# Two column groups of 64 in place of four of 32 in the gathered products of the last two stages

## The chip, the core and the metric

The kernel runs on one core of a Trainium2 chip. The metric is the device time of one execution in microseconds (us). Before the change the median of three runs was 2387.02 us (2375.99 to 2387.16). The numbers of the profile come from one profiled execution with a span of 2382.7 us.

Five engines work side by side, each on its own queue in order: TensorE (PE, with the weight loads shown as PEld), VectorE (DVE), ScalarE (ACT), GpSimd (POOL) and SyncE (SP). They meet at semaphores. Sixteen DMA engines move data between the device memory (HBM) and the on-chip memory.

## The reference

Two transformer-like blocks of width 1024 over 512 tokens. The end of the second block is what matters here: a product-key retrieval of single-neuron experts.

```python
def block(xb):                       # 128 tokens at a time, four blocks
    q = (xb @ w_query).reshape(TOKEN_BLOCK, P_HEADS, 2, P_HALF)
    s = jnp.einsum('thpk,hpnk->thpn', q, sub_keys)
    ...                              # top 16 per head: eidx [128, 8, 16], gates g
    u = u_tab[eidx]
    act = gelu(einsum('td,thkd->thk', xb, u))
    return jnp.einsum('thk,thkd->td', g * act, v_tab[eidx])
```

Each token picks 8 x 16 = 128 of 16384 experts. For each of them a row of `u_tab` and a row of `v_tab` (1024 floats, 4 KB) is needed. The output of a token is the weighted sum of its 128 rows of `v_tab`. After that comes the residual sum and a last norm.

## The kernel before, in words

The last part runs in six stages, `STAGES = (("U", 0), ("V", 0), ("U", 1), ("V", 1), ("V", 2), ("V", 3))`. The number is the block of 128 tokens. A stage has 128 gathers.

- In a U stage gather k takes, for each of the 128 tokens, the row of `u_tab` of its expert k, and VectorE forms the dot products. For blocks 2 and 3 there are no U stages: TensorE multiplies all of `u_tab` (in a transposed copy, `ucols`, 128 panels) with those tokens in the `dense` products (L1112), which run beside the two U stages, and the `ext` steps (L1125, L1139, with ScalarE and VectorE) pick the chosen values out of them beside the V stages 0, 1 and the first steps of ("V", 2).
- In a V stage one gather belongs to one token: its 128 rows of `v_tab` land on the 128 partitions, 0.524 MB. Gather k of the stage has m = k // 4 and j = k % 4 and belongs to token 32 j + m. The weighted sum of the rows over the partitions is a product on TensorE, with the token's 128 weights as the stationary operand.

The products of a V stage (L1166 to L1179) are written so that a token's result lands in its own row of PSUM. The stationary operand has 32 columns, cut out of a window: 64 columns of zeros with the token's weights in column 32. The cut starts at 32 - m, so that the weights stand in column m and all others are zero. The product goes to partitions 32 j to 32 j + 31, which is column group j of the array; four groups can be at work at a time. All 32 steps m accumulate in the same two PSUM banks (`PS[0]` for the first 512 of the 1024 output columns, `PS[1]` for the other half). A step has eight products: half 0 with j = 0 to 3, then half 1 with j = 0 to 3. In the trace each of these products of 32-bit floats is two weight loads and two matmuls (2048 matmul records for 1024 products).

The windows lie in `win` (1024 columns, two window pairs). ScalarE fills them: `windows(t, s)` (L2582 to L2590) copies the weights of the eight tokens of steps 2 s and 2 s + 1 (mark `wn`). It waits until product 8 s - 9 of the stage is done, for then the pair before the last is free. GpSimd sets `win` to zero once (L2682).

Gathers are issued by GpSimd (L2693 to L2719) in order, into 36 slots at this stage. A gather into a slot waits for the product that read the slot last (mark `vm`). TensorE waits for each gather's own semaphore before the first product that reads it. The first product of a stage waits for VectorE to have read the stage before (mark `y`, L2077). VectorE's `finish` (L2073 to L2087) then forms the residual sum and the mean square, GpSimd the root, VectorE the output, and SyncE writes it.

`rowb` holds, in columns 0 to 1023 and 2048 to 3071, the transposed tokens of blocks 2 and 3 (`h2T`), which the dense products read as their moving operand. The last dense products are beside steps 0 to 2 of ("V", 1). Columns 1024 to 2047 hold the gain of the last norm.

Of the kernel before, what the change touches and what calls it, by code (L numbers as in the profile page):

```python
# [50 lines left out]
NJ = 128  # L51
# [88 lines left out]
def build(nc, packs, rows, brows, x, meta, W, skT, ucols, utab, vtab, out):  # L140
    ctx = ExitStack()
    with ctx:
# [13 lines left out]
        rowb = sb("rowb", NROW)  # L156
        mod = sb("mod", 16)
        sm = sb("small", 640)
        PS = [ctx.enter_context(nc.psum_tensor(f"ps{i}", [128, 512], F32)) for i in range(8)]
# [149 lines left out]
        dn = sm[:, 160:164]  # L309
# [41 lines left out]
        eidf = dead("rot", 128)  # L351
        jk2 = dead("cos", 1024)
        win = dead("wmask", 1024)
        left = [A2b[:, 0:128], A2b[:, 128:256]]
        junk = [jk2[:, 0:512].bitcast(BF16), jk2[:, 512:1024].bitcast(BF16), A2b[:, 512:1024].bitcast(BF16)]
        cand, jm = (A2b[:, 512:640], A2b[:, 256:384]), (A2b[:, 512:1024], jk2[:, 512:1024])
# [16 lines left out]
        gs, comes = [], []  # L373
# [12 lines left out]
        for n in range(len(STAGES) * NB):  # L386
            free = [i for i in range(NG) if comes[i] == n] + free
            i = free.pop(0)
# [8 lines left out]
        at = Marks()  # L397
# [72 lines left out]
        def gathered(st, t, k):  # L470

            n = STAGES.index((st, t)) * NB + k
            return slot_at[n], (sems[f"l_g{slot_at[n]}"], 16 * times[n])
# [54 lines left out]
        def tensor_program(e):  # L528
            P = Lane(e, "pe", sems, at)
# [95 lines left out]
            for t in range(NT + 4):  # L625
# [3 lines left out]
                if t == 4:  # L629
                    P.wait_ge(*at["meta_v", "s"])  # L630
                    for k in range(8):
                        ins = e.transpose(PS[3][:, k * NM:(k + 1) * NM], mrow[:, k * 128:(k + 1) * 128], ident[0:NM, 0:NM])
# [3 lines left out]
            o = ring(("lr", 0), "ev_v")  # L636
# [5 lines left out]
            o = ring(("lr", 1), "ev_v")  # L642
# [7 lines left out]
            for a in range(2):  # L650
                for j, (c0, c1_) in enumerate(((0, TX), (TX, TA))):
                    o = ring(("gate", a, j), "ev_v")
# [3 lines left out]
                             stop=True).then_inc(*P.mark("mm", "gate", a, j))  # L656
# [64 lines left out]
            o = ring(("sv", 0), "ev_a", hi4)  # L721
            P.wait_ge(*at["ev_a", "svT", 1])
            for t in range(NT):
                ins = e.transpose(o[:, t * 128:(t + 1) * 128], svT[:, t * 128:(t + 1) * 128], ident)
            ins.then_inc(*P.mark("mm", "sv", 0))
            o = ring(("sv", 1), "ev_a", hi4)
# [107 lines left out]
            for n, (name, i, j) in enumerate(LATE):  # L834
                p = 7 + n // NT
                pv = panel("w1", p)
                o = ring((name, i, j, 0), "ev_a", (4, 5))
# [71 lines left out]
            for q in range(4):  # L909
# [9 lines left out]
                for i in range(4):  # L919
                    pv = panel("ff2", 4 * q + i)  # L920
                    end = (q, i) == (3, 3)
                    for t in range(NT):
                        o = ring(("ff2", q, i, t), "ev_v", fb[:4] if end else fb)
                        c = slice(t * 128, (t + 1) * 128)
# [234 lines left out]
            for st, t in STAGES:  # L1159
                if st == "U":  # L1160
                    for k in range(NB):
                        beside_gathers(st, t, k)
                    P.wait_ge(*at["wgt", t])
                    turn("w_t", t, w_[:, t, :], ("w_c", t))
                    continue
                for m in range(32):  # L1166
                    P.wait_ge(*at["wn", t, m // 2])
                    if t and m == 0:
                        P.wait_ge(*at["y", t - 1])
                    for hf in range(2):  # L1170
                        for j in range(4):
                            i, landed = gathered("V", t, 4 * m + j)
                            c0 = 64 * (4 * (m % 4) + j) + 32 - m
                            P.wait_ge(*landed)
                            ins = e.matmul(PS[hf][32 * j:32 * j + 32, :], lhsT=win[:, c0:c0 + 32],  # L1175
                                           rhs=gs[i][:, hf * 512:(hf + 1) * 512], start=(m == 0), stop=(m == 31))
                            if hf:
                                ins.then_inc(*P.mark("vm", t, 4 * m + j))
                    beside_gathers(st, t, m)  # L1179
# [954 lines left out]
        def scalar_program(e):  # L2134
# [446 lines left out]

            def windows(t, s):  # L2582

                dst = win.rearrange("p (s m j c) -> p s j m c", s=2, m=2, j=4)[:, s % 2, :, :, 32]
                A.wait_ge(*at["rstd", "win"])
                A.wait_ge(*at["w_c", t])
                if t or s > 1:
                    A.wait_ge(*at[("vm", t, 8 * s - 9) if s > 1 else ("vm", t - 1, 119 + 8 * s)])
                e.activation(dst, wT[:, t % 2, :].rearrange("p (j m) -> p j m", j=4)[:, :, 2 * s:2 * s + 2], ACT.Copy
                             ).then_inc(*A.mark("wn", t, s))  # L2590
# [18 lines left out]
        def gpsimd_program(e):  # L2609
# [91 lines left out]
            def rstd_out(t):  # L2701
                G.wait_ge(*at["fin_m", t])
                power(sm[:, 8:9], sm[:, 0:1], 128, 1).then_inc(*G.mark("fin_r", t))

            for st, t in STAGES:
                for k in range(NB):
                    if (st, t, k) == ("U", 1, 32) or (t >= 2 and k == 40):
                        rstd_out(t - 1)
                    if st == "U":
                        G.wait_ge(*at[decoded(t, k)])  # L2710
                        if t and k >= BEHIND:
                            for what, a, z in pace("U", t, k - BEHIND):
                                if what == "dense" and z > a:
                                    G.wait_ge(*at["dn", z - 1])
                        gather(st, t, k, eid[:, t, k:k + 1])
                    else:
                        m, j = divmod(k, 4)
                        G.wait_ge(*at["id_c", t])
                        gather(st, t, k, eidT[:, t, 32 * j + m:32 * j + m + 1])  # L2719
# [195 lines left out]
```

## Time and profile before

| | |
|---|---|
| median of three runs | 2387.02 us |
| span of the profiled execution | 2382.7 us (the median lies 4.3 us above it) |
| TensorE busy (matmul) | 2110.9 us, 89% |
| TensorE weight loads | 1574.1 us, 66% |
| VectorE busy | 1310.0 us, 55% |
| GpSimd busy | 889.7 us, 37% |
| ScalarE busy | 640.9 us, 27% |
| gathers (queue q0) | 402.70 MB, 44.3% of the sixteen DMA engines' span |
| mean granted TensorE clock | 0.932 of 2.4 GHz |

Busy times are sums over the span. Matmul records overlap, since the four column groups work side by side, and a busy time counts the time in which at least one record is open. The gathers all lie in the last 1310 us. "Issue" as a cause of idle time means that the profile shows nothing the engine waited for, and "remote" that the releaser is not known.

### The profile page before, as it was taken

Reading aid. Unit: us, or ns where it says so; the run is one execution under the profiler, and the core shown is the slowest. Engines: PE = TensorE matmul, PEld = TensorE weight load, DVE = VectorE, ACT = ScalarE, POOL = GpSimd, SP = SyncE. Lnnn points to the kernel's source line nnn. Section 1 sums busy time; section 2 is a strip of 40 time slices with the busy share of each in tenths; the row PEclk is TensorE's granted clock in tenths of the full one; section 3 lists DMA queues with packets and bytes.
Section 4 is the critical chain, followed back from the end, with each engine's and each line's share of the span. In section 5 each row is a group of like instructions: output and inputs, shape, how many; then the busy total and the mean of one; then the engine's idle time right before and its main releaser. Section 6 shows DMA issues by size and latency. Waiting matters only on the chain.

```text
span 2382.7 us, 31290 instructions
## 1 busy us (share of the span) xinstructions
PE 2110.9 (89%) x12505; PEld 1574.1 (66%) x12505; DVE 1310.0 (55%) x2926; ACT 640.9 (27%) x1077; POOL 889.7 (37%) x821
## 2 busy tenths in 40 slices
PE   9999999999999998899999788899898889867656
PEld 8776889889887875888888654577785345311212
DVE  5855476776456466659788865489763123300000
ACT  4345332222453333331111143421111334200000
POOL 0500000000000000104567566556667666666764
PEclk9999999999999998999999988899999889977878
DMA  5111244444213210227999999879999999999997
GB/s 199 54 36 71 89 186 177 177 177 165 96 59 106 71 54 18 89 97 274 358 417 416 381 341 349 305 283 408 411 412 419 377 354 349 337 399 370 365 387 273
DMA packets 147057, 590.03 MB, mean 248 GB/s; under 512 B 16336, under 2 KB 16464, under 8 KB 134240
## 3 DMA queue, kind: packets, MB, share of 16 engines
q0 software_dynamic: 110592, 402.70, 44.3%
q1 hardware_dynamic: 35136, 178.80, 19.8%
q10 hardware_dynamic: 1184, 6.53, 0.7%
q8 instruction: 99, 1.62, 0.3%
q14 instruction: 46, 0.38, 0.0%
HBM read 584.29 MB, written 3.67 MB: 247 GB/s over the span
## 4 chain that ended last, share of the span: by engine, by line
PE 37%; issue 10%; DVE 9%; POOL 4%; DMA 4%; another core or an unknown queue 4%; ACT 3%; DVEq 0%; SPq 0%; POOLq 0%; ACTq 0%
PE ps L1175 12%; PE ps L1112 6%; PE ps L570 4%; PE ps L571 4%; PE ps L572 4%; PE ps L1125 4%; DVE cols L2005 3%; POOL big L2698 2%; DMA raw<-ucols 2%; ACT Ir L2555 1%; ACT Ir L2557 1%; DMA big<-utab,cols 1%; PE ps L1139 1%; PE ps L961 1%
## 5 line engine op out<-in xcount | busy, mean ns | idle before, releaser
L1112 PE MATMUL ps<-rowb,raw 128*128 128x256 f32 x2048 | 460.8, 385 | 22.7 <-DMA raw<-ucols 17.8
L1112 PEld LDWEIGHTS ps<-rowb,raw 128*128 128x128 f32 x2048 | 389.2, 193 | 90.5 <-issue 23.9
L2620 POOL TENSOR_TENSOR small<-small,cols 128x1 f32<-128x1 f32 (+3 forms) x33 | 29.3, 889 | 889.2 <-DVE small L1621 386.9
L1175 PE MATMUL ps<-big,cols 128*32 128x512 f32 x932 | 271.2, 686 | 33.8 <-issue 28.3
L2698 POOL DMA_INDIRECT big<-vtab,big x233 | 226.8, 973 | 130.2 <-issue 58.2
L1175 PE MATMUL ps<-Aj,cols 128*32 128x512 f32 x516 | 183.4, 680 | 63.2 <-issue 54.1
L2698 POOL DMA_INDIRECT big<-utab,cols x139 | 174.4, 1255 | 93.5 <-issue 35.4
L2005 DVE CUSTOM_DVE_ANT_0 cols<-big 128x1024 bf16<-128x1024 f32 x139 | 167.9, 1227 | 42.1 <-DMA big<-utab,cols 35.3
L2058 DVE TENSOR_TENSOR cols<-cols,ps 128x512 f32<-128x512 f32 x64 | 43.9, 688 | 259.4 <-remote 165.6
L2544 ACT ACTIVATE Aj<-ps 128x512 f32<-128x512 f32 x64 | 67.9, 1063 | 405.1 <-PE ps L1112 302.2
L1125 PE MATMUL ps<-Aj,Ir 128*128 128x64 f32 x1024 | 153.9, 292 | 23.4 <-issue 15.6
L570 PE MATMUL ps<-xhb,whb 128*128 128x512 f32 (+1 forms) x432 | 167.4, 388 | 5.9 <-ACT fbig L2399 3.0
L571 PE MATMUL ps<-xhb,wlb 128*128 128x512 f32 (+1 forms) x432 | 164.4, 380 | 0.0
L572 PE MATMUL ps<-xlb,whb 128*128 128x512 f32 (+1 forms) x432 | 164.0, 380 | 0.0
L2077 DVE TENSOR_TENSOR cols<-ps,g2b 128x512 f32<-128x512 f32 x8 | 5.2, 688 | 286.9 <-remote 153.2
L1125 PEld LDWEIGHTS ps<-Aj,Ir 128*128 128x128 f32 x1024 | 138.0, 206 | 33.9 <-issue 21.4
L2698 POOL DMA_INDIRECT Aj<-vtab,big x129 | 123.6, 958 | 82.1 <-remote 34.8
L2555 ACT ACTIVATE Ir<-ps,cols 128x512 f32<-128x512 f32 x128 | 87.5, 683 | 245.1 <-remote 143.1
L1175 PEld LDWEIGHTS ps<-big,cols 128*32 128x32 f32 x932 | 54.9, 118 | 141.6 <-issue 127.0
L570 PE MATMUL ps<-whb,ah 128*128 128x256 f32 x512 | 146.0, 285 | 0.8 <-DVE al L1655 0.8
L571 PE MATMUL ps<-whb,al 128*128 128x256 f32 x512 | 143.9, 281 | 0.0
L572 PE MATMUL ps<-wlb,ah 128*128 128x256 f32 x512 | 143.8, 281 | 0.0
(393 smaller groups left out, 4746.3 us busy)
## 6 DMA issues: line engine op xcount, KB each, us to landing
raw<-ucols SPq DMA_DIRECT2D x128, 512.0 KB
raw<-ff SPq DMA_DIRECT2D x32, 1024.0 KB, 4.9
raw<-w SPq DMA_DIRECT2D x24, 1024.0 KB, 4.8
raw<-ada SPq DMA_DIRECT2D x24, 1024.0 KB, 4.8
raw<-wo SPq DMA_DIRECT2D x8, 1024.0 KB, 4.7
raw<-wq SPq DMA_DIRECT2D x8, 1024.0 KB, 4.8
hres<-x SPq DMA_DIRECT2D x8, 512.0 KB, 5.7
big<-vtab,big POOLq DMA_INDIRECT x233
```

The lines of the kernel that those rows point to most:

```text
L570: e.matmul(o, lhsT=lh, rhs=rh, start=(k == 0), stop=False)
L571: e.matmul(o, lhsT=ll, rhs=rh, start=False, stop=False)
L572: ins = e.matmul(o, lhsT=lh, rhs=rl, start=False, stop=(k == n - 1))
L1112: ins = e.matmul(PS[b][:, c:c + 256], lhsT=un[j % NU][:, k, :], rhs=h2T[k // 4][:, k % 4, :], start=(k == 0), stop=(k == 7))
L1125: ins = e.matmul(PS[b][:, c:c + JC], lhsT=Ir[:, (g % 2) * 512 + q * 128:(g % 2) * 512 + (q + 1) * 128], rhs=Atd[:, 4 * g + q, :], start=Tr ...
L1175: ins = e.matmul(PS[hf][32 * j:32 * j + 32, :], lhsT=win[:, c0:c0 + 32], rhs=gs[i][:, hf * 512:(hf + 1) * 512], start=(m == 0), stop=(m == ...
L2005: e.tensor_tensor_reduce(out=junk[k % 3], in0=gs[i], in1=h2[:, t, :], scale=1.0, scalar=0.0, op0=ALU.mult, op1=ALU.add, accum_out=act[:, t ...
L2058: e.tensor_tensor(jm[n % 2], jm[n % 2], PS[(5, 7)[n % 2]][:, :], ALU.mult).then_inc(*V.mark("ex_p", (r, n)))
L2544: e.activation(Adt[:, jl:jl + 2, :], PS[2 + pair % 2][:, :].rearrange("p (j t) -> p j t", j=2), ACT.Copy).then_inc(*A.mark("dv", pair))
L2555: e.activation(one, PS[KEYS2[g % 2]][:, :], ACT.Abs, bias=pidx).then_inc(*A.mark("ex_a", r, g))
L2620: return e.tensor_tensor(dst, src, mh[0:p, 0:n], ALU.pow)
L2698: e.indirect_dma_start(gs[i], None, utab if st == "U" else vtab, bass.IndirectOffsetOnAxis(ap=idx, axis=0)).then_inc(sems[f"l_g{i}"], 16)
```

## The change

In ("V", 2) and ("V", 3) the stationary operand has 64 columns, and the product goes to partitions 64 (j // 2) to 64 (j // 2) + 63, so that two column groups exist. The weights stand in column 32 (j % 2) + m of the cut, which is the same row of PSUM as before. In each group two tokens of a step accumulate, and the order of j is 0, 2, 1, 3, so that the groups take turns. The windows are 128 columns wide, with the weights in column 64, and lie in `wide`, two pieces of `rowb` of 1024 columns, which the dense products have read for the last time. GpSimd sets them to zero at gather 64 of ("V", 1), after a wait for the last dense product. `windows` writes there in these two stages; since it is another buffer, the first two windows of ("V", 2) no longer wait for products of ("V", 1). The stages before are as they were.

```diff
+        wide = [rowb[:, o:o + 1024] for o in (0, 2048)]
...
+                    if t >= 2:
+                        for hf in range(2):
+                            for j in (0, 2, 1, 3):
+                                i, landed = gathered("V", t, 4 * m + j)
+                                c0 = 128 * (4 * (m % 2) + j) + 64 - 32 * (j % 2) - m
+                                P.wait_ge(*landed)
+                                ins = e.matmul(PS[hf][64 * (j // 2):64 * (j // 2) + 64, :], lhsT=wide[m // 2 % 2][:, c0:c0 + 64],
+                                               rhs=gs[i][:, hf * 512:(hf + 1) * 512], start=(m == 0 and j % 2 == 0),
+                                               stop=(m == 31 and j % 2 == 1))
+                                if hf:
+                                    ins.then_inc(*P.mark("vm", t, 4 * m + j))
+                        beside_gathers(st, t, m)
+                        continue
...
-                dst = win.rearrange("p (s m j c) -> p s j m c", s=2, m=2, j=4)[:, s % 2, :, :, 32]
-                A.wait_ge(*at["rstd", "win"])
+                if t < 2:
+                    dst = win.rearrange("p (s m j c) -> p s j m c", s=2, m=2, j=4)[:, s % 2, :, :, 32]
+                    A.wait_ge(*at["rstd", "win"])
+                else:
+                    dst = wide[s % 2].rearrange("p (m j c) -> p j m c", m=2, j=4)[:, :, :, 64]
+                    A.wait_ge(*at["rstd", "wide"])
                 A.wait_ge(*at["w_c", t])
-                if t or s > 1:
+                if t and t != 2 or s > 1:
...
+                    if (st, t, k) == ("V", 1, 64):
+                        G.wait_ge(*at["dn", NJ - 1])
+                        e.memset(wide[0], 0.0).then_inc(*G.mark())
+                        e.memset(wide[1], 0.0).then_inc(*G.mark("rstd", "wide"))
```

## Rows read from the trace of the kernel before

**Rows 1.** Busy us per engine (x instructions) by stretch: PE, PEld, DVE, ACT, POOL; clock, DMA share, GB/s

```profile
1150.00:1250.00 100.00, 97.46 (x458) 84.06 (x457) 87.51 (x243) 14.88 (x14) 68.02 (x53) 1.00 1.00 399
...
1850.00:1950.00 100.00, 83.75 (x560) 43.20 (x559) 23.86 (x37) 34.95 (x61) 64.75 (x70) 0.86 0.98 365
...
2150.00:2250.00 100.00, 68.05 (x364) 20.32 (x356) 5.19 (x7) 2.38 (x11) 68.38 (x72) 0.80 0.96 363
2250.00:2383.00 133.00, 85.38 (x347) 20.44 (x346) 5.19 (x7) 2.17 (x10) 76.38 (x81) 0.79 0.87 338
```

**Rows 2.** The same view, of short stretches in the last two stages

```profile
2080.00:2110.00 30.00, 15.19 (x19) 2.13 (x20) 0.00 (x0) 0.00 (x0) 21.48 (x23) 0.62 1.03 418
...
2230.00:2245.00 15.00, 14.88 (x124) 6.72 (x120) 1.28 (x1) 0.81 (x4) 9.31 (x10) 0.99 0.91 331
2255.00:2290.00 35.00, 17.01 (x26) 2.31 (x25) 0.00 (x0) 0.21 (x1) 24.63 (x26) 0.59 1.03 415
...
2353.00:2363.00 10.00, 9.45 (x57) 3.38 (x57) 0.00 (x0) 0.43 (x2) 7.40 (x8) 0.82 0.87 282
2363.00:2374.00 11.00, 10.11 (x82) 3.93 (x80) 0.35 (x1) 0.43 (x2) 0.18 (x1) 1.00 0.43 169
```

**Rows 3.** Order in time, TensorE, sparse: start us, us, engine, line, operation [idle before]

```profile
2096.65 0.13 PEld L1175 LDWEIGHTS ps<-hres,cols 128*32 128x32 f32 x1 [1.98 <-issue]
...
2098.04 1.01 PE L1175 MATMUL ps<-hres,cols 128*32 128x512 f32 x1 [1.79 <-issue]
...
2099.44 0.13 PEld L1175 LDWEIGHTS ps<-hres,cols 128*32 128x32 f32 x1 [2.67 <-issue]
```

**Rows 4.** Order in time, TensorE, dense: at the lower clock, then at the higher

```profile
2353.99 1.18 PE L1175 MATMUL ps<-Aj,cols 128*32 128x512 f32 x3
...
2354.84 1.18 PE L1175 MATMUL ps<-Aj,cols 128*32 128x512 f32 x3
...
2357.47 0.59 PE L1175 MATMUL ps<-raw,cols 128*32 128x512 f32 x1
...
2357.55 0.59 PE L1175 MATMUL ps<-big,cols 128*32 128x512 f32 x1
...
2357.90 0.59 PE L1175 MATMUL ps<-raw,cols 128*32 128x512 f32 x1
```

**Rows 5.** Order in time, ScalarE: windows 6, 7, 8 and 12 of ("V", 3)

```profile
2260.38 0.21 ACT L2589 ACTIVATE cols<-big 128x8 f32<-128x8 f32 x1 [15.32 <-issue]
2296.35 0.22 ACT L2589 ACTIVATE cols<-big 128x8 f32<-128x8 f32 x1 [35.76 <-PE ps L1175]
2299.34 0.22 ACT L2589 ACTIVATE cols<-big 128x8 f32<-128x8 f32 x1 [2.77 <-PE ps L1175]
...
2353.35 0.22 ACT L2589 ACTIVATE cols<-big 128x8 f32<-128x8 f32 x1 [19.67 <-remote]
```

**Rows 6.** Waits of GpSimd, 2080 to 2363 us: us in total, times, longest

```profile
POOL Aj L2698 <- remote: 22.5, 9, 3.9
...
POOL big L2698 <- PE ps L1175: 6.2, 10, 1.9
...
POOL hres L2698 <- remote: 4.1, 2, 3.8
POOL Aj L2698 <- PE ps L1175: 4.0, 3, 3.4
POOL big L2698 <- remote: 3.3, 1, 3.3
```

**Rows 7.** Order in time at the end: GpSimd's last gather, VectorE's first read of the result

```profile
2362.23 0.95 POOL L2698 DMA_INDIRECT big<-vtab,big  x1 [0.30 <-PE ps L1175]
...
2373.65 1.29 DVE L2077 TENSOR_TENSOR cols<-ps,g2b 128x512 f32<-128x512 f32 x2 [133.55 <-PE ps L1175]
```

**Rows 8.** Groups by shape: the earlier 64-column products; one line: the memset of `win`

```profile
L827 PE MATMUL ps<-big 128*64 128x512 f32 x16 | 8.3, 598 | 0.0
...
L2682 POOL MEMSET cols<- x1: 948/948/948, 1012.7 to 1012.7; 128x1024 f32 x1
```

## The prediction

> **What bounds the kernel now.** I read the page's slices first, then the table by stretches, then the chain of waits, and last the order in time on TensorE, ScalarE and GpSimd in the last two stages.
>
> The change touches ("V", 2) and ("V", 3), which lie between about 2030 and 2374 us. There the only heavy stream is gathers, 0.524 MB each. GpSimd issues one every 1.25 us when nothing holds it: 0.95 us of work and 0.30 us before the next [rows 7]. In the U stages the DMA engines move 399 GB/s while TensorE is 97% busy, but in the last stretches of V only 363 and 338 [rows 1].
>
> These two stages are not even. They alternate between two kinds of stretch. In a sparse one DMA runs at 415 to 418 GB/s, the granted clock averages about 0.6, and TensorE starts only 19 records in 30 us or 26 in 35 us; in a dense one it starts 124 records in 15 us at a granted share of 0.99 (that is 2.4 GHz) and DMA falls to 331 [rows 2]. In the sparse stretch a weight load at 2096.65 us is followed by its matmul at 2098.04 and by the next load at 2099.44 [rows 3], although both are put down to "issue", a wait for nothing that the profile shows.
>
> ScalarE's window writes are a clock for TensorE's true progress, since window s needs product 8s-9 done. From 2260.38 to 2296.35 us TensorE got from gather 39 to gather 47 of the last stage, 4.5 us for each; the next eight took 3.0 us [rows 5]. The slots run out meanwhile: GpSimd was held back by marks of TensorE (or a releaser the profile cannot name) for 40.1 us in 25 waits [rows 6]. Without them, at 0.30 us each, 32.6 us of issue would not have been lost.
>
> So what ends last here is TensorE's uneven progress, acting through the slots on the gathers, and at the very end TensorE itself: product 87 was done at 2353.35 us [rows 5] and the last at about 2373.6, when VectorE reads the result [rows 7]. That is 40 gathers in 20.2 us, while DMA was busy for only 0.43 of the last 11 us [rows 2], 4.7 us, so it ended near 2367.7.
>
> **The change part by part.** *Products.* The number stays: per step m of four gathers, eight products, each two records. Now each covers 64 columns, and two column groups exist in place of four. In a dense stretch four records on four groups start within 0.1 us, and the next four 0.43 us later: 2357.47 to .55, then 2357.90 [rows 4]. So a step of 16 records takes 4 x 0.43 = 1.7 us, or 0.43 us a gather. A 64-column record of an earlier part, 128x512 as well, averages 598 ns [rows 8] against 0.59 us for a 32-column one [rows 4], so width costs nothing in itself and the halved concurrency costs all: 8 x 0.43 = 3.4 us a step, 0.86 us a gather. At 1.2 GHz a round of four takes 0.85 us (2353.99 to 2354.84) [rows 4], which makes 1.7 us a gather. If the two groups did not overlap at all it would be 16 x 0.43 = 6.8 us a step, again 1.7 a gather. The upper ends lie above the 1.25 us of issue, the lower one below it. I take 0.86: a TensorE that issues freely then still overtakes the gathers by 0.39 us each.
>
> *The sparse mode.* Its cause no row names. It comes when only one 32-column strip is at work, and it costs 32.6 us of lost issue plus the lag at the end. With 64-column strips twice the array is at work in each record, and the share of time with a record in flight rises, so it may not set in or may end sooner. Bounds: everything comes back, or nothing does, or the dense stretches, being the only ones that catch up, get twice as long. The first is -32.6 us of issue. At the end DMA would be done 5.5 us after the last issue, as now (2362.23 to 2367.7) [rows 7, 2]; TensorE, keeping up, would then have six rounds, 2.6 us, where it now ends 5.9 us after DMA: another -3.3 us. Together -36 us.
>
> *What may hold it back is DMA.* With TensorE dense, DMA moved 331 and 282 GB/s against 415 to 418 in sparse stretches [rows 2]. At 363 GB/s, a stretch with both kinds, GpSimd issues 72 in 100 us, one in 1.39 us [rows 1]; at 331 GB/s a gather would take 1.58 us, not 1.25, so a TensorE that is always dense need gain nothing. So the gain lies between 0 and 36 us. The dip has two readings: that four streams read at once beside the DMA writes (two streams might halve it), or that it merely follows GpSimd's pauses. I take the middle, -18 us, and -2 us for a tail with half of its lag gone: -20.
>
> The Trainium skill, SBUF — State Buffer, section "Who interferes with whom", says that DMA never contends with a compute engine. By it the dip is not caused by the products, DMA would stay near 418 GB/s under a TensorE that keeps up, and the sum would be the full -36 us. The trace disagrees as far as it goes: dense stretches of 10 and 15 us, much longer than GpSimd's longest pause of 3.9 us [rows 6], average 282 and 331 [rows 2].
>
> *Order of products.* j runs 0, 2, 1, 3, so the third gather is waited for before the second. In the first half of a step this costs at most one interval of 1.25 us when TensorE is caught up, and products behind it (TensorE is in order) wait too, then ScalarE's next window, which has a whole pair of steps of slack. Between 0 and 1.25 us at the end, since the last gather is last in both orders; I take 0.
>
> *Windows.* The copy still writes 8 columns in 0.22 us [rows 5] and waits for the same products; the first two of ("V", 2) lose a wait for the stage before and can come early, behind weights that come late anyhow: 0. *Memsets.* Two of 128x1024 on GpSimd, 0.948 us each [rows 8] and up to 0.30 ahead of each, 2.5 us, in the gather queue at gather 64 of ("V", 1). Behind them stand 64 gathers of that stage, and TensorE behind those. Cover: DMA in that stretch runs at a share of 0.98, with a backlog of several gathers, and GpSimd is only 65% busy [rows 1], so the engines don't run dry; uncovered it is 2.5 us. Below nothing it can't be. I take 0. Its wait for the last dense product is over long before: that product belongs to step 2 of this stage, and the memset comes as far in as gather 64.
>
> *Sum.* Span 2382.7 - 20 = 2363; the median of before lies 4.3 us over the profiled span, so 2367 us.
>
> **The rivals.** *A, all comes back* (chance 0.17): no sparse stretch, gathers at 1.25 us: 2387 - 36 = 2351 us. For it: in U stages a TensorE that never rests and 399 GB/s go together [rows 1]. Against it: none of the V stretches shown had both.
>
> *B, nothing changes* (0.23): TensorE keeps up better, but DMA sinks to the 331 to 365 GB/s of its dense stretches [rows 1, 2], or the sparse mode stays as it is and the longer catch-up is covered: 2387 us, within 12. For it: the V1 stretch with TensorE never sparse ran at 365 [rows 1].
>
> *C, slower* (0.30): the sparse mode stays, and half the concurrency decides. Place: the catch-up from product 87 to the end. 40 gathers x 0.43 = 17 us of it become 34, so +17 us. The catch-ups in the middle (124 records in 15 us is one) double too, but GpSimd is free meanwhile; only that part counts by which the next shortage of slots comes with fewer products done. I put it at as much again less what the 36 slots hold, +13. Together +30: 2417 us. The point from which it decides is a sparse stretch that still lasts 20 us or more: TensorE then falls some 15 gathers behind and needs 15 / (1/0.86 - 1/1.25) = 41 us to catch up, where 0.43 us a gather needs 10.
>
> *The change does not do what it says*: two groups that don't overlap, 1.7 us a gather against 1.25. Then each of the last stages takes 128 x 1.7 = 218 us where at 1.39 it takes 178. It would be about +80 us; the overlap of four groups [rows 4] makes it unlikely, 0.03, inside C's chance.
>
> **How the numbers follow.** Forecast -20 us: 0.30. A 0.17, B 0.23, C 0.30. The likeliest is the forecast, 2367, ahead of C by its sum with A (one mechanism, two sizes); its own range is 2351 to 2378. The range over all reaches from 2347 (A and a little) to 2425 (C and its spread). What a measurement can tell from no change is 0.5%, 12 us. Faster 0.47, same 0.23, slower 0.30.
>
> **What would show it.** Right: ScalarE's windows in the last two stages come about 10 to 12 us apart, with no gap like 36 us; GpSimd's waits for TensorE shrink from 40 us to under 20; the granted clock from 2080 us on rises from 0.80 [rows 1] to over 0.9; L1175's successor starts two records within 0.1 us and the next two 0.43 later. Wrong: single records 1.4 us apart stay with a granted share of 0.6 (C); or they vanish while the gathers' rate stays under 360 GB/s (B); or rounds of one record (no overlap). The time between the last landing and VectorE's first read shows C by itself: about 6 us now, over 15 then.

## The result, and the profile after

The changed kernel takes 2401.67 us (median of four runs, 2396.63 to 2402.86), the kernel before 2381.51 us (median of four, 2374.89 to 2387.16; the forecast set out from 2387.02, the median of the first three). The ratio is 1.0083, with a 95% interval of 1.0056 to 1.0110: slower by 13 to 26 us, where I had forecast 20 us faster. Of the cases of the prediction it is C, slower, in kind, with a smaller size.

Times in this part are from one profiled execution of each kernel. I measure from VectorE's first read of the result of ("V", 1), the moment from which the change can act on the products, to its first read of the result of ("V", 3). That is 342.5 us before (2031.1 to 2373.7) and 359.4 us after (2026.4 to 2385.8), so 16.9 us of the loss are in this profile. (The start lies 4.7 us earlier after than before. That is not the change's doing as far as the runs tell: in the kernel before and in those below that are like it up to there it lies between 2023.7 and 2032.8 us.) I call the *tail* the time from the start of the last gather to that last read.

First the end, in order of time: GpSimd's last gather and VectorE's first read, in the kernel after.

```profile
2363.18 0.95 POOL L2716 DMA_INDIRECT big<-vtab,big  x1 [0.30 <-PE ps L1177]
...
2385.78 1.29 DVE L2091 TENSOR_TENSOR cols<-ps,g2b 128x512 f32<-128x512 f32 x2 [145.51 <-PE ps L1177]
```

The last gather starts within a microsecond of that of before, but the read is 22.6 us behind it, where it was 11.4 [rows 7]. The table by stretches tells what TensorE did in the tail (stretch and its length, then PE, PEld, DVE, ACT and POOL busy with instructions, granted clock, DMA share, GB/s). Before:

```profile
2362.20:2373.70 11.50, 10.91 (x85) 4.04 (x81) 0.05 (x1) 0.43 (x2) 0.95 (x1) 1.00 0.47 187
```

and after, with a sparse and a dense stretch from the middle of ("V", 2):

```profile
2363.20:2385.80 22.60, 22.54 (x105) 8.15 (x101) 0.02 (x1) 0.43 (x2) 0.93 (x1) 1.00 0.24 95
2097.00:2112.00 15.00, 5.48 (x6) 1.09 (x6) 0.00 (x0) 0.00 (x0) 9.36 (x10) 0.50 1.03 417
2120.00:2135.00 15.00, 11.93 (x51) 4.72 (x47) 0.00 (x0) 0.00 (x0) 11.35 (x13) 0.97 1.00 390
```

TensorE has a record open for all of the tail, at full granted clock, and DMA is done early. It is 105 records at two in 0.43 us, 22.6 us; before it was 85 at four in 0.43 us, 9.1 us, and a rest. The 0.43 us can be read off TensorE's own rows after, near the end:

```profile
2382.98 0.59 PE L1177 MATMUL ps<-hres,rowb 128*64 128x512 f32 x1
2383.00 0.59 PE L1177 MATMUL ps<-big,rowb 128*64 128x512 f32 x1
2383.41 0.59 PE L1177 MATMUL ps<-hres,rowb 128*64 128x512 f32 x1
```

The sparse stretches are still there. The one above has 6 records in 15 us at the lower clock level and DMA at 417 GB/s, as [rows 2] had, and its records start at multiples of 0.70 us from each other:

```profile
2109.48 1.01 PE L1177 MATMUL ps<-hres,rowb 128*64 128x512 f32 x1 [1.79 <-issue]
2111.58 1.01 PE L1177 MATMUL ps<-hres,rowb 128*64 128x512 f32 x1 [1.09 <-issue]
2112.98 1.01 PE L1177 MATMUL ps<-big,rowb 128*64 128x512 f32 x1 [0.39 <-issue]
```

ScalarE's window writes show the same unevenness as [rows 5]: a gap of 32.9 us, then one of 4.1.

```profile
2114.55 0.22 ACT L2607 ACTIVATE rowb<-big 128x8 f32<-128x8 f32 x1 [32.89 <-remote]
2118.90 0.22 ACT L2607 ACTIVATE rowb<-big 128x8 f32<-128x8 f32 x1 [4.13 <-PE ps L1177]
```

The second place is the start of ("V", 2). There TensorE, which was held by the stage before, has a backlog of landed rows and works beside it through the last `ext` steps. GpSimd has one long pause. In order of time, the two gathers on either side of it, before and then after:

```profile
2038.84 0.94 POOL L2698 DMA_INDIRECT big<-vtab,big  x1 [0.30 <-issue]
2044.83 0.93 POOL L2698 DMA_INDIRECT Aj<-vtab,big  x1 [5.05 <-PE ps L1125]
```

```profile
2034.06 0.94 POOL L2716 DMA_INDIRECT big<-vtab,big  x1 [0.30 <-issue]
2045.59 0.93 POOL L2716 DMA_INDIRECT Aj<-vtab,big  x1 [10.60 <-PE ps L1126]
```

The pause is 10.60 us where it was 5.05. What it waits for can be read in the code and in TensorE's rows. The gather is the 33rd of the stage. Its slot is a piece of `Aj` that no gather has used yet, and it comes free when an `ext` product has read it (mark `("ex", 1, 55)`). The code puts that product behind the first three steps of ("V", 2), and TensorE works in order. These are TensorE's first record of the stage and that product, before and then after:

```profile
2032.54 1.03 PE L1175 MATMUL ps<-Aj,cols 128*32 128x512 f32 x1 [7.40 <-ACT cols L2589]
...
2043.50 1.06 PE L1125 MATMUL ps<-Aj,Ir 128*128 128x64 f32 x8
```

```profile
2027.77 1.09 PE L1177 MATMUL ps<-Aj,rowb 128*64 128x512 f32 x1 [4.34 <-issue]
...
2044.26 1.06 PE L1126 MATMUL ps<-Aj,Ir 128*128 128x64 f32 x8
```

Each product is over 0.27 us ahead of the gather, at 2044.56 and 2045.32 us. The way there took 11.0 us before and 16.5 after, 5.5 more; three steps at two records in 0.43 us in place of four should take 3 x 1.7 = 5.1 us more.

Between the two places the gathers come as they did. From the 37th gather of ("V", 2) to the last it is 312.0 us before (2050.23 to 2362.23) and 312.2 after (2050.99 to 2363.18). So 5.5 us at the start of ("V", 2), 0.2 between and 11.2 in the tail make up the 16.9. GpSimd's waits from 2080 to 2363 us, other than "issue" (us in total, times, longest), sum to 41.2 us after. Before they were 41.5: the 40.1 of [rows 6] and 1.4 us in four short waits that are not shown there. The largest after are

```profile
POOL Aj L2716 <- remote: 25.8, 10, 5.6
...
POOL big L2716 <- remote: 7.6, 2, 3.8
POOL Aj L2716 <- PE ps L1177: 5.4, 8, 3.3
```

and the stretches that answer to [rows 1] show a granted clock that rose, from 0.80 and 0.79 to 0.81 and 0.87, and DMA at nearly the rate of before (the second stretch is 11.8 us longer and holds the tail, at a granted clock of 1.00 and with little DMA left):

```profile
2150.00:2250.00 100.00, 78.13 (x287) 28.70 (x285) 5.19 (x7) 1.95 (x9) 68.38 (x71) 0.81 0.96 371
2250.00:2394.80 144.80, 111.88 (x408) 40.82 (x404) 5.18 (x7) 2.60 (x12) 76.40 (x81) 0.87 0.80 310
```

### The profile page after: what moved, and what is told of

It is laid out like the page before. It is cut to its first block, busy times and chain, and to the rows that moved or that the text cites. A ratio compares the mean times of both kernels' runs of the same rounds, so it can differ in the third digit from the quotient of the medians.

```text
span 2394.8 us, 31292 instructions
## 1 busy us (share of the span) xinstructions
PE 2158.2 (90%) x12505; PEld 1616.7 (68%) x12505; DVE 1309.8 (55%) x2926; ACT 640.9 (27%) x1077; POOL 889.2 (37%) x823
## 4 chain that ended last, share of the span: by engine, by line
PE 42%; DVE 10%; issue 8%; another core or an unknown queue 3%; POOL 3%; DMA 2%; ACT 2%; DVEq 0%; POOLq 0%; ACTq 0%; SPq 0%
PE ps L1177 11%; PE ps L1113 7%; PE ps L1189 4%; PE ps L571 4%; PE ps L1126 4%; PE ps L572 4%; PE ps L573 4%; DVE cols L2019 3%; POOL big L2716 2%; PE ps L1140 1%; ACT Ir L2569 1%; DMA raw<-ucols 1%; PE ps L962 1%; DMA big<-utab,cols 1%
## 5 line engine op out<-in xcount | busy, mean ns | idle before, releaser
L1113 PE MATMUL ps<-rowb,raw 128*128 128x256 f32 x2048 | 456.0, 383 | 22.7 <-DMA raw<-ucols 17.8
L1177 PE MATMUL ps<-Aj,rowb 128*64 128x512 f32 x444 | 194.8, 634 | 38.4 <-issue 38.0
L1177 PE MATMUL ps<-big,rowb 128*64 128x512 f32 x344 | 156.0, 645 | 13.8 <-issue 13.7
L1189 PE MATMUL ps<-big,cols 128*32 128x512 f32 x588 | 155.3, 709 | 6.1 <-issue 4.2
```

The lines of the kernel that those rows point to most:

```text
L1113: ins = e.matmul(PS[b][:, c:c + 256], lhsT=un[j % NU][:, k, :], rhs=h2T[k // 4][:, k % 4, :], start=(k == 0), stop=(k == 7))
L1177: ins = e.matmul(PS[hf][64 * (j // 2):64 * (j // 2) + 64, :], lhsT=wide[m // 2 % 2][:, c0:c0 + 64], rhs=gs[i][:, hf * 512:(hf + 1) * 512], ...
```

## The experiments

The theory, T: the change costs only where TensorE has a backlog of landed rows to work off and somebody waits for it. It does that at two records in 0.43 us in place of four. There are two such places, the start of ("V", 2) and the tail; I knew the second when the first experiments went out, and found the first later. Rivals: the memsets (M), the order of j (O), wide products that cost wherever they run (W, S). The question beside it is what makes TensorE sparse. The expectations have further letters, each explained where it stands; H is T in its first wording.

**The memsets alone**, in the kernel before.

```diff
+        wide = [rowb[:, o:o + 1024] for o in (0, 2048)]
...
+                    if (st, t, k) == ("V", 1, 64):
+                        G.wait_ge(*at["dn", NJ - 1])
+                        e.memset(wide[0], 0.0).then_inc(*G.mark())
+                        e.memset(wide[1], 0.0).then_inc(*G.mark("rstd", "wide"))
```

> The kernel before with GpSimd's two memsets and their wait alone (32-column products as before, the zeroed pieces are not read). Theory H (the halved concurrency of the products costs the time, in the catch-ups and at the very end): within 5 us of the kernel before. Rival M (the memsets push 64 gathers of the stage before back, or the wait does): +3 to +15 us over the kernel before, and the gathers of the last two stages start that much later.

Measured: 2379.37 us, ratio to before 1.0000 (0.9973 to 1.0026); pause 5.17 us, tail 11.5. M falls.

**The plain order**, in the kernel after.

```diff
-                            for j in (0, 2, 1, 3):
+                            for j in (0, 1, 2, 3):
```

> The kernel after with j in the order 0, 1, 2, 3, so that two products in a row go to one group of columns. Theory H: what counts is how many groups run at once; four records in a row on one group leave less of them side by side, so the dense stretches get slower than 0.86 us a gather and the kernel is 10 to 60 us slower than the kernel after, the end of TensorE over 25 us behind the last gather's issue. If TensorE hands work ahead to the other group as well as before, it is equal to the kernel after. Rival O (the order 0, 2, 1, 3 makes TensorE wait for a later gather): 5 to 15 us faster than the kernel after.

Measured: 2399.42 us, ratio 1.0075 (1.0048 to 1.0102), the same as after. O falls. The 10 to 60 us more that the expectation has for four records in a row on one group did not come either. Pause 11.28 us, tail 24.6.

**Fillers**, in the kernel before: four full-width products of 16-bit floats more in each step of the last two stages, two behind each half, into an unused bank. (The expectation speaks of two a step; the trace has 256 filler records in 64 steps.)

```diff
+                        P.wait_ge(*at[held[6]])
...
+                        if t >= 2:
+                            for _ in range(2):
+                                e.matmul(PS[6][:, :], lhsT=identb, rhs=g2b[:, 0:256].bitcast(BF16), start=True, stop=True)
                     beside_gathers(st, t, m)
```

> The kernel before with two extra bf16 products (128x128 by 128x512, into a free PSUM bank, nothing reads them) after each step of four gathers in the last two stages. Theory I (the sparse mode, one record each 1.4 us, comes from an array that has too little to do): the sparse stretches go or shrink, GpSimd's waits for TensorE fall from 40 us to under 15, and the kernel is 15 to 35 us faster than before. Rival D (the sparse mode comes from the gathers running at their full 417 GB/s): the sparse stretches stay, and the kernel is equal to before or up to 15 us slower.

Measured: 2397.38 us, ratio 1.0072 (1.0048 to 1.0095). More work for TensorE does not end the sparse stretches: the filler itself is started late, on the same multiples of 0.70 us (TensorE in order of time).

```profile
2096.80 1.01 PE L1176 MATMUL ps<-Aj,cols 128*32 128x512 f32 x1 [1.78 <-issue]
2099.60 0.58 PE L1182 MATMUL ps<-g2b,small 128*128 128x512 bf16 x1 [1.79 <-issue]
2101.70 0.59 PE L1182 MATMUL ps<-g2b,small 128*128 128x512 bf16 x1 [1.52 <-issue]
```

And it reproduces the change's loss without the change. The pause grows to 8.94 us and the tail to 25.6. In the tail eight records of the stage and two fillers take 1.54 us (2369.97 to 2371.51), so a step takes 3.1 us in place of 1.7, and three steps take 4.1 us more; the pause grew by 3.9. With two ways to slow the catch-up and the same two places hit, T gains. The idea that a busier array would stay out of the sparse mode, on which my forecast stood, falls.

**Both halves of a gather together**, in the kernel before.

```diff
-                    for hf in range(2):
-                        for j in range(4):
+                    for q in range(8):
+                            hf, j = (q % 2, q // 2) if t >= 2 else (q // 4, q % 4)
```

> The kernel before with both halves of a gather's product in a row in the last two stages (j outside, halves inside), so that a slot comes free with its own gather and not at the end of the step, and four records in a row go to one group. If the sparse mode is a matter of what each instruction waits for, its stretches stay; slots come free one to three gathers sooner, worth 0 to -5 us. If four records in a row on one group cost concurrency, the catch-ups go from 0.43 to up to 1.7 us a gather and it is 10 us or more slower. My guess is within 6 us of the kernel before.

Measured: 2384.90 us, ratio 1.0016 (0.9995 to 1.0036); pause 5.37 us, tail 14.2. The tail is 2.8 us longer with two products in a row on one group. The slots come free no better: GpSimd's waits from 2080 to 2363 us, other than "issue" and less 0.30 us each, are 31.2 us (61.2 in 100 waits), against 32.8 before (41.5 in 29).

**The change in ("V", 2) alone**; ("V", 3) as before.

```diff
-                    if t >= 2:
+                    if t == 2:
                         for hf in range(2):
...
-                if t < 2:
+                if t != 2:
                     dst = win.rearrange(...)
```

> The change in stage V2 alone; V3 keeps the 32-column products of before. Theory T (the loss is made only where nothing else can be waited for: after the last gather of V3, where the products left over go through TensorE two at a time in place of four): V2's result is ready as late as in the changed kernel at most, but V3's gathers are issued while it catches up, so only what V2's lag holds back of V3's first gathers counts (0 to 6 us), and the stretch from the last gather to VectorE's read of the result is 11 to 12 us again. Total 0 to +6 us against before, ratio 1.000 to 1.003. Rival S (the longer catch-up holds back slots in every stage alike): half the loss stays, +7 to +12 us, ratio 1.003 to 1.005, with the last gather late by as much.

Measured: 2390.58 us, ratio 1.0018 (0.9991 to 1.0046). The tail is back at 11.6 us, the long pause stays:

```profile
2047.65 0.94 POOL L2716 DMA_INDIRECT Aj<-vtab,big  x1 [10.00 <-PE ps L1126]
...
2367.46 0.95 POOL L2716 DMA_INDIRECT big<-vtab,big  x1 [0.30 <-PE ps L1189]
```

**Four groups again for steps 24 to 31** of both stages, in the kernel after.

```diff
-                    if t >= 2:
+                    if t >= 2 and m < 24:
                         for hf in range(2):
...
-                if t < 2:
+                if t < 2 or s >= 12:
                     dst = win.rearrange(...)
```

> The changed kernel with 64-column products for steps 0 to 23 of V2 and V3 only, and the 32-column products of before (four column groups) for steps 24 to 31 of each. Theory T (the loss is the backlog after the last gather, worked off two products at a time): the backlog of the end is four at a time again, tail 11 to 13 us in place of 22.6, time 8 to 11 us under the changed kernel (ratio to before 1.000 to 1.004). Rival S (the loss builds up along V2 and V3): tail short, but the last gather later by as much; ratio 1.006 or over.

Measured: 2391.47 us, ratio 1.0054 (1.0034 to 1.0073). VectorE's read, in order of time, is 11.1 us behind the last gather, and the pause is again 10.50:

```profile
2050.23 0.94 POOL L2716 DMA_INDIRECT Aj<-vtab,big  x1 [10.50 <-PE ps L1126]
...
2369.04 0.95 POOL L2716 DMA_INDIRECT big<-vtab,big  x1 [0.30 <-PE ps L1189]
...
2380.12 1.29 DVE L2091 TENSOR_TENSOR cols<-ps,g2b 128x512 f32<-128x512 f32 x2 [134.31 <-PE ps L1189]
```

So the tail's term goes with the last eight steps, though the 24 steps before them are still wide. The ratio lies between what T and S allowed. I had left the first place out of T; with it the profile is explained (349.0 us from read to read, 6.5 more than before, of which the pause makes 5.5), while the medians are 10.3 us apart, and for the rest I have no place.

**Half the bytes a gather**, in the kernel before: rows of 2 KB; the right half of each tile keeps older data.

```diff
+                if st == "V" and t >= 2:
+                    e.indirect_dma_start(gs[i][:, 0:512], None, vtab.rearrange("e (h d) -> (e h) d", h=2), bass.IndirectOffsetOnAxis(ap=idx, axis=0)
+                                         ).then_inc(sems[f"l_g{i}"], 16)
+                    return
```

> Before, but the gathers of V2 and V3 fetch 2 KB a row in place of 4 KB (the right half of each tile keeps older data; the output is not the reference's): as many gathers, as many products, half the bytes. Theory B (TensorE starts an instruction only each 0.70 us while the rows come in at full rate): with half the bytes TensorE is dense all through V2 and V3, hardly anything is left over after the last gather (tail 3 to 6 us in place of 11.4), and the gathers run at GpSimd's own pace of about 1.25 us, 128 in 160 us. Span from V1's result to the last read 342.6 us falls to 325 to 335. Rival G (it is the issuing of gathers on GpSimd that holds TensorE's instructions back): the sparse stretches with their 0.70 us grid stay, at half the GB/s (about 210), and the time is within 5 us of before.

Measured: 2384.76 us in one run, inside the range of before. The table by stretches, then TensorE in order of time:

```profile
2090.00:2120.00 30.00, 17.60 (x57) 4.18 (x60) 0.00 (x0) 0.43 (x2) 18.25 (x20) 0.58 0.59 167
```

```profile
2097.88 1.01 PE L1175 MATMUL ps<-big,cols 128*32 128x512 f32 x1 [1.79 <-issue]
2100.68 1.01 PE L1175 MATMUL ps<-big,cols 128*32 128x512 f32 x1 [1.79 <-issue]
2103.48 1.01 PE L1175 MATMUL ps<-Aj,cols 128*32 128x512 f32 x1 [1.79 <-issue]
```

DMA has a share of 0.59, and the same sparse stretch stands there up to 2112 us, where a catch-up begins; tail 11.5 us. The rate of bytes is not its cause: B falls, and G, the issuing of gathers, stands.

**A slower pace of gathers**, in the kernel before: a small memset ahead of each gather of the last two stages, of 64, 128, 192 or 256 columns.

```diff
+                    if (st, t, k) == ("V", 2, 0):
+                        G.wait_ge(*at["dn", NJ - 1])
+                    if st == "V" and t >= 2:
+                        if (t, k) > (2, 0):
+                            G.wait_ge(*at["rstd", "pc", t if k else t - 1, (k - 1) % NB])
+                        e.memset(rowb[:, 0:256], 0.0).then_inc(*G.mark("rstd", "pc", t, k))
```

> Before, with a small GpSimd memset (64 columns) ahead of each gather in V2 and V3, so that gathers are issued some 0.2 to 0.4 us further apart (1.25 us to about 1.5 us). Theory B or G (TensorE is sparse only while gathers are issued back to back): with gathers slower than about the mean pace of the stage (128 in some 166 us, 1.3 us each) TensorE keeps up, the pauses of GpSimd for a free slot (38 us in all) vanish, and the tail falls from 11.4 us to 4 to 7; the stage itself is 128 x 1.5 = 192 us in place of 166: in all +10 to +45 us. Rival N (TensorE is sparse for a reason of its own): sparse stretches stay, the pauses stay at over 20 us and the time grows by less than 10.

> Before, with a memset of 128 columns ahead of each gather of V2 and V3: an interval between 1.28 us (sparse) and 1.45 us (not sparse), about 1.34 us. Theory G (TensorE's sparse stretches come with gathers issued closer than some interval between these two): either none are left, then the last gather is issued 255 x 1.34 = 342 us after V2's first, in place of 368 us, tail 8 us, time down by 20 to 28 us (ratio 0.988 to 0.992), if the DMA engines move 390 GB/s beside a dense TensorE; if they give only the 360 GB/s of the run at 1.45 us, GpSimd pauses for slots, and the gain is 0 to 8 us. Or the sparse stretches stay and the time is before's within 5 us.

> As the run with 128 columns, with 192: about 1.40 us between gathers, 375 GB/s asked of the DMA engines. No sparse stretch: last gather 357 us after V2's first in place of 368, tail 8 us, time down by 10 to 15 us (ratio 0.994 to 0.996); if sparse stretches stay, before's within 5 us.

> As the run with the memset of 64 columns, with 256 columns: 0.2 us more between gathers. Theory B or G: TensorE dense in all of V2 and V3, no pauses, tail 4 to 7 us, and a time that is 25 us over that of the run with 64 columns. Rival N: sparse stretches stay.

| memset, columns | us between gathers | read to read, us | tail, us | ratio to before (95%) |
|---|---|---|---|---|
| none | 1.25 | 342.5 | 11.4 | 1 |
| 64 | 1.28 | 346.0 | 11.3 | 0.9988 (0.9966 to 1.0011) |
| 128 | 1.34 | 343.0 | 9.8 | 1.0026 (1.0006 to 1.0046) |
| 192 | 1.39 | 343.8 | 10.9 | 1.0011 (0.9990 to 1.0031) |
| 256 | 1.45 | 347.2 | 7.9 | 1.0005 (0.9977 to 1.0033) |

At 1.28 us the sparse stretches are those of before, as N has it, but the interval had hardly changed; at 1.45 there are none from 2080 us on, each 10 us up to 2360 hold 23 to 35 records, at the higher clock level. A stretch at 1.45, and two at 1.39, where sparse stretches still come, only later:

```profile
2200.00:2210.00 10.00, 7.73 (x30) 1.37 (x31) 2.94 (x5) 0.00 (x0) 8.98 (x14) 1.00 0.98 360
```

```profile
2090.00:2100.00 10.00, 8.88 (x33) 1.58 (x32) 0.00 (x0) 0.22 (x1) 8.81 (x15) 1.00 1.03 417
...
2160.00:2170.00 10.00, 7.70 (x9) 1.09 (x9) 0.00 (x0) 0.00 (x0) 8.81 (x15) 0.50 0.99 390
```

So the sparse mode in these stages depends on how closely the gathers are issued. It goes away at 1.45 us, and nothing is won: from 2080 us on GpSimd no longer pauses, but 1.45 us a gather is what the pauses had made of 1.25. (From the 37th gather of ("V", 2) to the last, 219 gathers took 312 us before, 1.425 each.) All five time the same within 0.5%. Neither the gain that I expected at 1.39 us (10 to 15 us) came, nor the loss at 1.45 us (25 us over the run at 1.28).

**The change at a slow pace.** If T holds, a kernel without a backlog does not mind the change. The changed kernel, with memsets of 256 columns (in a buffer free there) from the 41st gather of ("V", 2) on:

```diff
+                    if (st, t, k) == ("V", 2, 40):
+                        G.wait_ge(*at["w_c", 3])
+                    if st == "V" and (t, k) >= (2, 40):
+                        if (t, k) > (2, 40):
+                            G.wait_ge(*at["rstd", "pc", t if k else t - 1, (k - 1) % NB])
+                        e.memset(i1T[:, 0:256], 0.0).then_inc(*G.mark("rstd", "pc", t, k))
```

> The changed kernel, with a GpSimd memset of 256 columns ahead of each gather from the 41st of V2 on, so that gathers are 1.45 us apart, the interval at which the kernel before showed no sparse stretch and a tail of 7.9 us. Theory T (the change costs only where a backlog of landed rows has to be worked off): with no backlog there is nothing to work off two at a time in place of four; tail 8 to 9 us, no pauses of GpSimd, time that of the paced kernel before (ratio to before 1.000 to 1.003), so 10 to 15 us under the changed kernel without the pace. Rival W (wide products cost wherever they run): tail 12 to 20, the time stays at 1.008 or over.

Measured: 2410.43 us, ratio 1.0131 (1.0109 to 1.0154). The tail is 8.4 us, as T had it, and the time is not. The trace names why: the first memset waits for VectorE.

```profile
2076.47 0.31 POOL L2736 MEMSET big<- 128x256 f32 x1 [15.37 <-DVE big L2085]
```

That wait was mine, so I ran the pair that differs in the change alone, both with the pace from the 89th gather of ("V", 2) on, past that wait (40 becomes 88 in the diff).

> The changed kernel with a memset of 256 columns ahead of each gather from the 89th of V2 on (1.45 us between gathers), past the wait that held up the earlier paced run. Theory T (the change costs only where a backlog is worked off): same time as the kernel before with the same pace (within 3 us of h2_before_late_pace), tail 8 to 9 us, ratio to before 1.000 to 1.004. Rival W (wide products cost wherever they run): 10 us or more above h2_before_late_pace, ratio 1.006 or over.

> The kernel before with the same memsets from the 89th gather of V2 on. Both theories: tail about 8 us, no sparse stretch in V3, last gather 168 x 1.45 = 244 us after the 89th of V2, ratio to before 0.999 to 1.003.

Measured: 2391.49 us with the change, ratio 1.0019 (1.0003 to 1.0035), and 2385.15 us without, 0.9990 (0.9973 to 1.0008). The difference is 6.3 us where it was 20 without the pace. From read to read it is 353.4 and 345.8 us, and the tails are 10.4 and 7.9. That is neither within the 3 us of T nor the 10 us of W. Most of what is left stands in the rows of the pause, with the change and without:

```profile
2054.36 0.94 POOL L2716 DMA_INDIRECT Aj<-vtab,big  x1 [11.52 <-PE ps L1126]
```

```profile
2042.70 0.94 POOL L2698 DMA_INDIRECT Aj<-vtab,big  x1 [4.91 <-PE ps L1125]
```

The pause is 6.6 us longer, ahead of the first paced gather. I had expected 3 us at most in all, since I still counted one place. This row sent me back to the kernel after, where the same pause stands. It is 10.0 to 11.5 us in all six kernels with wide products at the start of ("V", 2), and 4.3 to 5.8 us in the others, but for the fillers' 8.94.

## Why the prediction was wrong

**The step that failed** is "The sparse mode", in which a bound of 36 us stands because a wider strip "may" keep TensorE out of it; the forecast took half of it, -18 us. The rows had only shown that sparse stretches come with few records on few columns. That is as well a consequence: a starved TensorE has few records. The fillers showed it, with more work and the same stretches, and the changed kernel shows 6 wide records in 15 us. The gain of 18 us at the gathers was 0: pauses of 41.2 us against 41.5, and 312.2 us for the last 219 gathers against 312.0.

**The -2 us in the tail** had the wrong sign with it: +11.2 us. I had worked out that width costs nothing in itself and concurrency all, 0.86 us a gather against 0.43; the tail's 105 records in 22.6 us are 0.86 for each four. But I then compared 0.86 with the 1.25 us of issue, and concluded that TensorE keeps up. A mean rate answers that; what sets the end is how fast a backlog is worked off once nothing else comes, and there the rate had been halved. The sign that the prediction named for this came true: DMA's share of 0.24 in the tail of 22.6 us is 5.4 us, so the read was some 17 us behind the last landing (an estimate), over the 15 that it gave.

**C's terms.** The catch-up from product 87 to the end was to grow by 17 us; between ScalarE's window 12 and the read it grew from 20.3 [rows 5, 7] to 31.5 us (2354.31 to 2385.78), by 11.2. The 17 took full concurrency at the higher clock for all 40 gathers before, and those needed 20.3 us, not 17. The +13 for the catch-ups in the middle was 5.5, and not in the middle of the stages but in one pause at the start of ("V", 2), on a wait that the prediction does not have: a gather that waits for an `ext` product behind three steps of the stage. In the middle TensorE falls behind and catches up while GpSimd's rate is what counts; there the doubled catch-up showed nowhere. In sum 16.9 in the profile, 20 in the medians, where C said 30.

**Right.** Two groups overlap (two records start 0.02 us apart). C had the mechanism, half the concurrency in a catch-up, and its chance of 0.30 was as large as the forecast's. The memsets cost nothing, though a memset took 0.97 us here against 0.948 [rows 8]. The order of j costs nothing. The granted clock rose a little, to 0.81 and 0.87 and not over 0.9, partly by the longer tail, and it bought nothing, since in the sparse stretches, where most of the low clock stands, TensorE starts one record in 0.7 to 2.8 us anyway.

**The bound of rival A**, -36 us, was not to be had by ending the sparse mode alone: the run at 1.45 us has none of it and takes as long. Whether TensorE can stay dense beside gathers at 1.25 us for long is open. My reading that dense products slow the DMA engines is weakened. At 1.39 us, 33 records in 10 us at the higher clock, four a gather, stand beside 417 GB/s, as much as the sparse stretches have. And before, in ("V", 1), TensorE ran rounds of four groups and `ext` products without a gap for 5 us beside 419 GB/s:

```profile
1845.00:1850.00 5.00, 5.00 (x52) 2.28 (x44) 0.00 (x0) 2.67 (x5) 2.66 (x3) 1.00 1.02 419
```

The Trainium skill, SBUF — State Buffer, section "Who interferes with whom", says that DMA never contends with a compute engine; by these two rows the trace agrees. What lowers the rate to 282 and 331 GB/s in the catch-ups [rows 2] is in part GpSimd's pause, which the prediction held to be too short for that. Before the stretch with 282 GB/s GpSimd issued nothing for 3.74 us, and DMA's rate is lowest right behind it; 6 us later, with DMA's share at 1.04, it is at 303 GB/s still, and that the pause does not explain.

```profile
2353.46 0.95 POOL L2698 DMA_INDIRECT Aj<-vtab,big  x1 [3.74 <-remote]
```

```profile
2354.00:2356.00 2.00, 2.00 (x16) 0.96 (x12) 0.00 (x0) 0.00 (x0) 1.39 (x3) 0.50 0.55 121
...
2360.00:2362.00 2.00, 1.63 (x11) 0.32 (x7) 0.00 (x0) 0.00 (x0) 1.62 (x2) 1.00 1.04 303
```

What makes TensorE start an instruction only at multiples of 0.70 us is not settled either. It isn't the bytes (half of them, same stretch) and not a lack of work (fillers). In these stages it came only with gathers issued closer than 1.45 us, and TensorE's weight loads, matmuls and fillers are all held alike. Before, the sparse stretches end in GpSimd's pauses. The starts at multiples of 0.70 us last until 2147.6, 2176.2 and 2293.4 us, and GpSimd pauses from 2144.0 to 2147.9, 2172.6 to 2176.5 and 2291.8 to 2293.6; the rounds of four at 2353.99 [rows 4] begin at the end of the pause above. I read that as a circle: close gathers make TensorE sparse, the slots run out, GpSimd pauses, and TensorE catches up. At 1.39 us a stretch ends at 2179.6 us without a pause (the next is from 2182.5), so a pause is not needed for it. The DMA queues that the page calls "instruction" moved 11 packets between 2050 and 2383 us before, far fewer than the held starts, so a load of code ahead of each start is unlikely. All that points at how TensorE is given its instructions while GpSimd issues gathers, but no run looked there.

## What to carry to other kernels

A mean rate that is fast enough does not make a halved peak rate free: look for each moment at which an engine works off a backlog while another waits for it (the end of the last stage, the first gather of a new one that waits for a product behind the backlog), and price the change there, as records left times the new interval. Removing idle time from an engine gives nothing when the producer's mean pace stays, and a stall whose cause no row names should enter a forecast as "stays", with its removal as the rival. When an experiment adds a wait, read the first instruction behind it before believing the time.

## What the runs showed of the hardware

- In the last two stages, with gathers of 128 rows issued 1.25 to 1.39 us apart, TensorE for up to some 30 us at a time (2082.7 to 2113.4 before) starts an instruction only at multiples of 0.70 us from the last, whatever it is (32- or 64-column, 16- or 32-bit), with rows of 4 KB at 417 GB/s and with rows of 2 KB at 187 (2084 to 2112 us). At 1.45 us no such stretch was left from 2080 us on. Why is open.
- Four column groups give four matmul records of 128x512 (32-bit) in 0.43 us, two groups two: a group's own pace is one in 0.43 us whether it is 32 or 64 columns wide.
- Slowing each gather by 16% (1.25 to 1.45 us) left the kernel's time unchanged within 0.33%, since pauses of about the same sum vanished.
